# Moving the expert selection of two token blocks out of the placing rounds of a two-layer transformer step

**Profile.** How to read it: one execution, slowest core, us unless ns; L and a number is a source line. 1 busy time by engine, 2 the same in 40 slices (tenths; PEclk the granted TensorE clock), 3 DMA queues, 4 the chain that set the end, 5 groups by cost and what they waited for, 6 DMA issues and landing times. The chain is left out here.

```text
span 3914.3 us, 39954 instructions
## 1 busy us (share of the span) xinstructions
PE 3671.8 (94%) x13726; PEld 2099.8 (54%) x13726; DVE 2598.2 (66%) x6024; ACT 689.5 (18%) x1571; POOL 1640.7 (42%) x1498
## 2 busy tenths in 40 slices
PE   5888888999999999999989897889999999999997
PEld 3456676655555555554445666765555555555543
DVE  6784897867666666676624749878677556566444
ACT  1142365300000000000013425551000000000000
POOL 0210255456566644444402004644777655445340
PEclk9989999999999999999999998999999999999999
DMA  6323134689999999999830122447999999989774
GB/s 250 117 83 119 38 108 135 222 312 401 372 375 379 375 376 378 368 378 358 355 126 2 62 108 76 124 136 276 358 410 410 388 350 361 363 335 360 297 294 159
DMA packets 365386, 1026.96 MB, mean 262 GB/s; under 512 B 30849, under 2 KB 132481, under 8 KB 364417
## 3 DMA queue, kind: packets, MB, share of 16 engines
q0 software_dynamic: 147456, 536.94, 35.7%
q1 hardware_dynamic: 118352, 436.07, 29.1%
q10 hardware_dynamic: 99376, 51.40, 4.7%
HBM read 965.07 MB, written 59.22 MB: 262 GB/s over the span
## 5 line engine op out<-in xcount | busy, mean ns | idle before, releaser
L1860 PE MATMUL ps<-colsT,arena 128*128 128x384 f32 x4096 | 1360.7, 487 | 5.8 <-DMA arena<-in_peer_ut 5.8
L1860 PEld LDWEIGHTS ps<-colsT,arena 128*128 128x128 f32 x4096 | 776.7, 190 | 585.5 <-issue 96.2
L1895 PE MATMUL ps<-arena 128*128 128x512 f32 x1536 | 676.5, 592 | 0.0
L1383 POOL DMA_INDIRECT proj<-in_peer_u,eidx x336 | 470.4, 1400 | 237.9 <-DVE modbc L1572 110.7
L1383 POOL DMA_INDIRECT proj<-in_peer_v,eidx x335 | 359.7, 1074 | 315.0 <-DVE colsT L1583 215.2
L1895 PEld LDWEIGHTS ps<-arena 128*128 128x128 f32 x1536 | 291.8, 190 | 345.2 <-issue 317.6
L1369 POOL TENSOR_SCALAR x<-iota,modbc 128x128 f32<-128x128 f32 x192 | 145.7, 774 | 711.5 <-ACT modbc L1698 549.8
L1572 DVE CUSTOM_DVE_ANT_0 proj<-proj,rows 128x1024 f32<-128x1024 f32 x336 | 399.7, 1223 | 58.9 <-DMA proj<-in_peer_u,eidx 56.6
L1583 DVE SCALAR_TENSOR_TENSOR colsT<-proj,modbc,colsT 128x1024 f32<-128x1024 f32 x330 | 409.5, 1285 | 15.0 <-DMA proj<-in_peer_v,eidx 15.0
L1895 PE MATMUL ps<-arena,x 128*128 128x512 f32 x768 | 337.7, 592 | 0.0
L1895 PE MATMUL ps<-arena,rows 128*128 128x512 f32 x768 | 337.7, 592 | 0.0
(11 more groups left out here) (292 smaller groups left out, 3691.1 us busy)
## 6 DMA issues: line engine op xcount, KB each, us to landing
arena<-in_peer_ut SPq DMA_DIRECT2D x256, 512.0 KB, 6.8
arena<-in_peer_v SPq DMA_DIRECT2D x256, 512.0 KB, 6.7
gmat_d<-arena ACTq DMA_DIRECT2D x24, 2048.0 KB, 9.3
arena<-gmat_d SPq DMA_DIRECT2D x64, 768.0 KB, 8.9
proj<-in_w_adaT SPq DMA_DIRECT2D x51, 512.0 KB, 9.0
modbc<-in_w_adaT SPq DMA_DIRECT2D x19, 512.0 KB, 9.1
rows<-in_w_adaT SPq DMA_DIRECT2D x18, 512.0 KB, 3.5
arena<-in_w_in SPq DMA_DIRECT2D x2, 4224.0 KB, 16.5
```

Of the source, the lines that this page charges most:

```text
L1383: pool.indirect_dma_start(ring[slots[at]], None, tab, bass.IndirectOffsetOnAxis(ap=eidx[:, b * SLOTS + q:b * SLOTS + q + 1], axis=0)).then ...
L1860: mm = pe.matmul(ps[:, 2 + j % 2, 0:ND], utab[:, j % UR, k], hT[:, k, NG:T], start=(k == 0), stop=(k == KT - 1))
L1895: mm = pe.matmul(ps[:, Y_BANKS[2 * d + c2], :], wT[j % CR][:, d * P:(d + 1) * P], vtab[:, j % VR, c2 * 512:(c2 + 1) * 512], start=(j == 0) ...
```

**Starting point.**

| | before |
|---|---|
| median of 3 runs | 3914.94 us (3912.93 to 3920.7) |
| the profiled execution | 3916.06 us, span 3914.3 us |
| TensorE matmul, busy | 3671.8 us (94%) |
| VectorE, busy | 2598.2 us (66%) |
| GpSimd, busy | 1640.7 us (42%) |
| ScalarE, busy | 689.5 us (18%) |
| moved by DMA | 1026.96 MB, mean 262 GB/s |

**Reference program.**

```python
def _peer(h, wq, subkeys, u, v):
    q = (hf @ wq).reshape(n, PEER_HEADS, 2, PEER_QUERY_DIM // 2)
    s = jnp.einsum('nhpd,hpkd->nhpk', q, subkeys)
    sv, si = lax.top_k(s, PEER_TOPK)
    cand = (sv[:, :, 0, :, None] + sv[:, :, 1, None, :]).reshape(n, PEER_HEADS, -1)
    cand_idx = (si[:, :, 0, :, None] * PEER_N_KEYS + si[:, :, 1, None, :]).reshape(n, PEER_HEADS, -1)
    top_v, top_pos = lax.top_k(cand, PEER_TOPK)
    experts = jnp.take_along_axis(cand_idx, top_pos, axis=-1)
    gates = jax.nn.softmax(top_v, axis=-1)
    ...
    act = jax.nn.gelu(jnp.einsum('td,tkd->tk', xb, u[eb]), approximate=False)
    return jnp.einsum('tk,tkd->td', gb * act, v[eb])
```

**Change tried.** The selection of block 0 no longer stands between the steps of placing round 3; all ten steps follow the round. The selection of block 1 no longer starts before the loop: its ten steps stand in groups 0 to 9, one in each (S_EARLY is 0). On ScalarE the copy of block 1's scores stands behind the 24th gelu and block 0's exponentials behind the 28th, and block 1's exponentials move from group 2 to group 8. FIRST is 48 in place of 24, and the loads and products of the next layer's modulation weights (layer 0 only, one in every second group, 48 of them) begin at group 12 in place of group 6.

```diff
-        A_FROM = 6
+        A_FROM = 12
...
-        FIRST = 3 * EARLY
+        FIRST = 6 * EARLY
...
-        S_EARLY = 6
+        S_EARLY = 0
+        SC_OUT_U = 24
...
                     for step in range(STEPS):
                         if step < G_STEPS:
                             scatter_rows(k - 1, step)
-                        route(k, step)
+                        if k < HEAD_K:
+                            route(k, step)
                         if k == 1 and step == 0:
                             mean(4)
                         if k == 1 and step == 1:
                             normed(4)
+                for step in range(STEPS):
+                    route(HEAD_K, step)
                 dve.sem_inc(routed, 1)
...
                     for step in range(G_STEPS):
                         spread(k - 1, step)
                         filler_out(k, step)
-                        if step == 3:
+                        if step == 3 and k < HEAD_K:
                             scores_out(k + 1)
                         for _ in range(G_U[k].count(step)):
                             gelu(j)
                             j += 1
-                    exps(k)
+                    if k < HEAD_K:
+                        exps(k)
                 while j < U_AHEAD:
                     gelu(j)
                     j += 1
+                    if j == SC_OUT_U:
+                        scores_out(LAST_K)
+                exps(HEAD_K)
```

**Forecast.** TensorE was taken to set the time. Minus 5 us for stalls, plus 9 for VectorE's lost lead and plus 2 to nothing for modulation loads made it about 4 us slower: 3919 us, range 3908 to 3936.

**Effect.** About level: a run takes 0.36% more time than it did.

| | before | after |
|---|---|---|
| median | 3915.93 us (7 runs) | 3929.20 us (7 runs, 3925.93 to 3931.85) |
| ratio to before | | 1.0036, 95% interval 1.0027 to 1.0045 |
| the profiled execution | 3916.06 us, span 3914.3 us | 3925.93 us, span 3924.1 us |
| TensorE matmul, busy | 3671.8 us | 3669.8 us |
| VectorE, busy | 2598.2 us | 2600.7 us |

The change makes the kernel 13.3 us slower. Two executions of the kernel before that stand beside the last experiment fell into a slower state (4512.44 and 4733.18 us, at a granted clock of 0.82 and 0.78) and count in no median here. The work of the engines is the same; TensorE waits at other places. A group of the loop is a u stage and a v stage; the last 28 groups, the short groups, have a v stage only.

The account below looks back on a forecast made before the run.

Parts of the forecast that it names:

- The term of the lost lead: Groups 0 to 9: VectorE just keeps pace, long steps and first rows come late; 3 to 6 us lost per layer.
- The term of the modulation loads: Short groups: the next layer's loads end six groups later while the DMA recovers a backlog slowly; 2 us lost or nothing.
- The term of the gain: Stages that run ahead: stalls from gathers competing for the DMA go as gathers start later; about 5 us gained in all.
- the two rows that it had picked: Stages that run ahead: TensorE's stalls of 2.85 us in layer 0 and 2.41 us in layer 1, waiting for a table tile.
- The placing round: Third placing round: one 1.18 us gap per step, read as ScalarE's copy out of PSUM; the round becomes no shorter.
- The strongest way to the other side: Third placing round: gaps belong to VectorE and vanish, seven of 1.18 us per layer beside the stall; about 3899 us.

Follow-up runs that it names:

- the last experiment: Kernel before with one added wait, so that GpSimd starts a layer's gathers only behind the 24th gelu: 3907.16 us, ratio 0.9982 to before.

**Why the prediction came out as it did.**

The forecast was 3919 us, slower by about 4, in a range of 3908 to 3936; measured were 3929.2, slower by 13.3. The direction and the places were right, the sizes were not. The sum of the forecast was minus 5 for stalls that go, plus 9 for VectorE's lost lead and plus 2 or nothing for the modulation loads (so 4 to 6); measured in the traces were minus 8.3, plus 14.7 and plus 6.1. All three terms were too small, and that the total still lies in the range is in part luck: the larger gain took back 3.3 of the 9.8 us by which the two losses were underrated.

**The main cause.** ScalarE works in program order, and the change put block 0's exponentials behind the gelu of the 28th stage ahead. VectorE had the selection ready at 771.6 us and waited 27.10 us for them; only then could it gate the first group (799.85 in place of 773.62) and GpSimd start the gathers (800.50 in place of 749.06). VectorE so came to the loop with a lead of 1.6 us, in place of 32. TensorE waited in group 1, for rows that had just been asked for, and in group 9, behind the long selection steps: 3.17 and 1.07 us in layer 0, 2.90 and 2.69 in layer 1. With the exponentials moved up by four gelus and nothing else, these waits were gone and the kernel took 3913.7 us, 15.5 less (14.3 when each is held against the kernel before of its own runs). That all ten selection steps of block 1 stand in the loop costs nothing, given a lead of some 20 us. The row numbers that the gathers need were written at 770.74; it is the program's semaphore, set behind the last selection step, that held them. How much of the loss is due to the late gathers and how much to the late gating was not tried by itself.

**The term of the lost lead** was put at 3 to 6 us per layer, 9 in all, from 104 us of work on VectorE against ten groups of 10.3 and rows that land late. Both places that it named, the first rows and the long steps in groups 7 and 8, are those at which TensorE waited, and the waits themselves came to 3.17 + 1.07 + 2.90 + 2.69 = 9.8. So near a match is in part luck, since no row of the kernel before priced them. What the term left out is the clock: behind the wait in group 1 TensorE was granted 0.50 of it for some 6 us in layer 0, and the v stage there took 8.46 us in place of 5.31; with layer 1's 6.89 and the two stages of group 9 (5.39 each) this is 4.9 more, 14.7 in all. So each layer lost over 7 us, more than the 6 allowed. A wait of TensorE was priced at its length alone, and it can cost the half clock behind it as well: 3.14 us more behind 3.17, 0.08 more behind 2.69. The Trainium skill's page "TensorE: Matmul & The Clock Gate", Part 1, says that the clock has two levels, chosen by how busy the engine has been, and that the point at which it changes differs from run to run; the traces agree: 0.50 after idle times of 3.17 and 2.90 us, but 1.00 in group 9 of layer 1, after 2.69; and at one and the same place of the stages ahead 1.00 after 2.85 us in the kernel before and 0.50 after 2.84 with the modulation loads moved.

**The term of the modulation loads** was put at 2 us or nothing, and it was 6.1 in the profile: 47.28 us for eight v stages of the short groups, in place of 41.20. The forecast named the right thing, loads that end in the short groups, but had no price for it from the rows. One can be worked out, as an estimate: in program order the request for a tile stands behind a load that waits for the v stage of its group to end; a tile lands in 9.2 us (the median of these loads after), two products take 2.3 and the next gating 0.5, together 12.0, and two short groups last 10.3. So each of the three late tiles can hold TensorE by up to 1.7 us, or 5 in all, and 1.77 of half clock came on top. The later loads alone, in the kernel before, cost 4.0 us (ratio 1.0011, interval 1.0002 to 1.0020); with the last tile back in group 100 and the exponentials moved up the short groups ran through. For the longest of the waits the rows show the chain: a request at 1862.20, its first product on VectorE at 1872.47 behind 4.89 us of waiting for the tile, and the v stage at 1875.47 behind 2.46 us of waiting for VectorE. That the waits belong to these loads is shown; that they add up by just the estimate's sum is argued.

**The term of the gain** was put at 5 us, the largest stall of each layer. It was 8.3: between the start of the stages ahead and the first v stage there were 71.02 and 71.45 us before and 67.08 after. The forecast counted the two rows that it had picked and not the stretch, which also holds a stall of 0.55 in layer 0 and, in layer 1, a clock of 0.50 behind the stall of 2.41. The stretch differs between executions: with only the modulation loads moved later, which come behind it, it took 73.21 us in layer 0, where the first stall was 1.06 and the clock fell behind the second. Its reason was right: with the gathers of the kernel before held back from 749 to 779 us, and every selection left in place, both stretches ran through and the kernel took 3907.2 us, 8.9 less than the kernel before beside it. From 760 to 770 us the DMA was 1.03 busy before, 0.65 with the gathers held back and 0.55 after the change.

**The placing round** was said to become no shorter, its gaps of 1.18 us being ScalarE's copies and not VectorE's selection. That held: the gaps are 1.18 with the selection gone from the round, and it ends its last step at the same time (734.40 in place of 734.56). That ScalarE's copies make the gaps follows from the order of the program and was not tried by itself. The strongest way to the other side, 3899 us by gaps that vanish, so fell. Its sum holds only the gaps (fourteen of 1.18 are 16.5 us); the stall that it names beside them would have made it about 3893.

The sum by terms is -8.3 + 14.7 + 6.1 = 12.5 us, against 13.3 measured. With the exponentials moved up and the modulation loads done by group 100 the moved selection gives 3906.7 us, 8.1 less than the kernel before beside it, and the single wait on the gathers gives the kernel before 8.9. So no gain of the moved selection by itself shows here; what it brought was the later start of the gathers.

**What to carry to other kernels.**

When work moves on one engine, follow what it needs from the engines that serve it: a few hundred nanoseconds of exponentials, placed at the end of another engine's queue, held VectorE for 27 us and the gathers with it. Count a stretch from its first to its last row, not by its largest gap, and give every wait of TensorE of some microseconds a second, possible price, the lower clock behind it. A load that is asked for a fixed number of groups ahead has the lead of the shortest groups it is used in, so the schedule has to end before these begin.

**What the runs showed of the hardware.**

The clock fell to 0.50 after idle times of 3.17, 2.90 and 2.46 us in the kernel after, of 2.41 in layer 1 of the kernel before, and of 2.84 and 2.72 in the kernel before with later modulation loads, but not after 2.85 in layer 0 of the kernel before nor after 2.69 in group 9 of layer 1 after: the length of a gap alone does not tell which gap costs more than itself. At the half clock a v stage of 5.31 us took up to 8.46.

A gather started afresh gave its first row 5.4 us after GpSimd's issue (800.50 to 805.91), and the products of the next four rows followed 1.3 to 2.5 us apart. With the gathers begun at 783 us (exponentials moved up) and at 779 us (gathers of the kernel before held back) the first row took 5.0 and 4.6.

Changing ScalarE from gelu to the exponential cost 1.28 us, and back the same. The Trainium skill's page "ScalarE: Activation LUTs", What ACT_TABLE_LOAD costs, gives about 1283 ns for the load, which the trace has as 1.28 us, and a drain of about 1380 ns beside it, of which the trace shows nothing: the exponential began 1.32 us after the gelu's end (797.01 to 798.33).
